# Entry of a two-engine layer norm: shared row statistics, first weight tiles in exchanged halves, and 22 products of ones

## The chip, the cores and the metric

The kernel runs on the 8 cores of one Trainium2 chip as one program. Each core has TensorE (matrix products), VectorE, ScalarE, GpSimd and SyncE (here the issuer of the weight DMAs), which work through their own instruction queues and meet through semaphores. The cores don't talk to each other: each computes the same keys and values for all 256 prompt rows, and its own 32 prompt rows and one sample stream of 16 rows for the rest. The metric is the device time in microseconds (us) of the slowest core. The profile numbers come from one profiled execution, read on its slowest core, number 3.

## The reference

One layer of a streaming encoder. What matters here is its entry:

```python
def layer_norm(x, g, b):
    xf = x.astype(jnp.float32)
    mu = jnp.mean(xf, axis=-1, keepdims=True)
    var = jnp.mean(jnp.square(xf - mu), axis=-1, keepdims=True)
    y = (xf - mu) * lax.rsqrt(var + LN_EPS) * g.astype(jnp.float32) + b.astype(jnp.float32)
...
    xp = layer_norm(x_prompt, ln_in_g, ln_in_b)
    xs = layer_norm(x_sample, ln_in_g, ln_in_b)
...
    proj = h @ w_in_l
```

`x` has rows of 2048 numbers (`D`). The projection `proj` gives queries, keys and values of two kinds of attention heads, and three narrow gate columns per head. Then come forgetting attention (8 heads), gated delta rule (8 heads), an output projection, a second layer norm, a SwiGLU network with 5632 inner columns, and a third layer norm.

## The kernel before

**Rows and their tiles.** A core reads 308 rows: two tiles of 128 prompt rows (t = 0, 1) and one of 52 rows (t = 2: 16 sample rows, its own 32, 4 more). They arrive in the order 2, 0, 1 (`X_ORDER`). In `entry_dve` VectorE does for each tile four `bn_stats`, one `bn_aggr`, an inverse root by nine small linked operations (`row_rsqrt`, `rsqrt`; `dve_link` makes each wait for the one before), and one scaling of 2048 columns. In `entry_pe` TensorE then transposes 16 column tiles k, three transposes each (128, 128 and 52 rows), into one of six PSUM banks. Tile k is evacuated with gain and bias into `xn`, odd k by VectorE, even k by ScalarE. For each quarter q (four tiles) ScalarE then rounds to a high part (`xs_hi`), VectorE subtracts for the low part (`xs_lo`, signal `xs_ready`), and each of them does its half of splitting one weight piece into `w_hi` and `w_lo`.

**Weights.** All weights come in pieces of 128 x 1024 float32 (512 KB), in one fixed order; piece g goes to a buffer `SLOT[g]`, at first one of the three buffers of `raw`, so its DMA waits until piece g - 3 has been split (`w_split`). ScalarE's half of the split is `split_act`, VectorE's is `split_dve`; both run four pieces ahead of TensorE (`SPLIT`). A key tile of 128 columns takes two pieces, one for the inner tiles k = 0 to 7 and one for k = 8 to 15; the order before is tile 0 first half, tile 0 second half, tile 1 first half, tile 1 second half. `kv_piece` runs three products per k (high x high, high x low, low x high), 24 in a piece.

**Around the pieces.** After each piece g each engine does its share of the steps listed for g, in the same order on each. After the last piece of a tile ScalarE evacuates it (`evac_tile_act`), behind its split of piece g + 4; VectorE convolves it (`conv_dve`), ScalarE takes a tanh, VectorE multiplies (`silu_dve`). `G_GATES` names the piece behind which the gate products stand: `gates_pe` runs 32 products for the 24 gate columns, waits for `gate_rows` (VectorE copies them out in `gates_dve`, which stands behind the convolution in its queue) and makes three small transposes. `tick_at(g)` gives the steps' number: tick 0 has the convolution of tile 0, tick 1 the prefix sums of the gates (`sums_pe`, line 701) and the first key transposes (`kturn_pe`).

**Further on.** 60 more pieces are key and value tiles. From the second block of queries on the pieces use 12 buffers, from the output projection on 19, whose first loads wait for the attention steps that free them.

## Time and profile before

| what | value |
|---|---|
| median of 3 runs | 908.54 us (906.46 to 909.36) |
| the profiled execution | 906.5 us, span 904.7 us |
| spans of the 8 cores | 899.3 to 904.7 us |
| TensorE busy | 761.6 us, 84% of the span |
| VectorE busy | 687.0 us, 76% |
| ScalarE busy | 514.1 us, 57% |
| DMA, mean over the span | 248 GB/s |
| the chain that ended last | DMA 37%, TensorE 35%, VectorE 21%, ScalarE 5% |

The span runs from the first to the last instruction on the core; the time of an execution holds a little more. Busy shares are means over stages with different limits, so they don't say what a change in one stage is worth. In the rows below, PE is TensorE's matmul part, DVE is VectorE, ACT ScalarE, POOL GpSimd, SP SyncE; `L582` is line 582 of the kernel before. A number in square brackets behind a row is idle time of the engine just before it, with what ended it. The column PEclk is the granted TensorE clock as a share of 2.4 GHz.

### The profile page before, as it was taken

Reading aid. Unit: us, or ns where it says so; the run is one execution under the profiler, and the core shown is the slowest. Engines: PE = TensorE matmul, PEld = TensorE weight load, DVE = VectorE, ACT = ScalarE, POOL = GpSimd, SP = SyncE. Lnnn points to the kernel's source line nnn. Section 1 sums busy time; section 2 is a strip of 40 time slices with the busy share of each in tenths; the row PEclk is TensorE's granted clock in tenths of the full one; section 3 lists DMA queues with packets and bytes.
Section 4 is the critical chain, followed back from the end, with each engine's and each line's share of the span. In section 5 each row is a group of like instructions: output and inputs, shape, how many; then the busy total and the mean of one; then the engine's idle time right before and its main releaser. Section 6 shows DMA issues by size and latency. Waiting matters only on the chain.

```text
span 904.7 us, 11290 instructions; the slowest of 8 cores (899.3 to 904.7 us)
## 1 busy us (share of the span) xinstructions
PE 761.6 (84%) x4226; PEld 600.5 (66%) x4226; DVE 687.0 (76%) x933; ACT 514.1 (57%) x694; POOL 37.1 (4%) x56
## 2 busy tenths in 40 slices
PE   0989999999999998988896998787878777777784
PEld 0689999999888997756674665455544554445452
DVE  7667788857994347465997998887888878777776
ACT  0646554532333444445784887676776766667673
POOL 1120100100000006000000000000000000000000
PEclk9999999999999998999996999999999999999999
DMA  9335644454663447796999999999999999999991
GB/s 247 107 117 143 181 143 138 143 159 133 176 189 100 139 126 241 249 313 213 285 344 327 341 322 342 324 338 328 339 329 335 330 332 333 332 325 339 319 344 53
DMA packets 61815, 224.27 MB, mean 248 GB/s; under 512 B 7229, under 2 KB 8029, under 8 KB 61197
## 3 DMA queue, kind: packets, MB, share of 16 engines
q1 hardware_dynamic: 60257, 218.52, 74.3%
q0 software_dynamic: 1504, 5.04, 2.0%
q8 instruction: 33, 0.54, 0.3%
q14 instruction: 21, 0.17, 0.1%
HBM read 219.78 MB, written 3.76 MB: 247 GB/s over the span
## 4 chain that ended last, share of the span: by engine, by line
DMA 37%; PE 35%; DVE 21%; ACT 5%; issue 2%; SPq 0%; ACTq 0%; DVEq 0%
PE bank L392 20%; DVE w_lo L370 12%; DMA raw<-in_w 9%; DMA region_ext<-in_w 6%; DMA region_x<-in_w 4%; DMA region_z<-in_w 4%; ACT w_hi L363 4%; PE bank L423 4%; DMA region_t<-in_w 4%; DMA S<-in_w 2%; DMA kc<-in_w 2%; DMA vcb<-in_w 2%; DMA region_vn<-in_w 2%; PE bank L950 1%; PE bank L966 1%
## 5 line engine op out<-in xcount | busy, mean ns | idle before, releaser
L370 DVE TENSOR_TENSOR w_lo<-raw,w_hi 128x1024 fp32r<-128x1024 f32 x146 | 177.3, 1225 | 99.7 <-ACT w_hi L363 98.9
L423 PE MATMUL bank<-w_hi,xst 128*128 128x512 f32 x448 | 198.7, 443 | 48.5 <-DVE w_lo L370 41.5
L363 ACT ACTIVATE w_hi<-raw 128x1024 fp32r<-128x1024 f32 x146 | 152.8, 1054 | 134.1 <-PE bank L392 67.2
L392 PE MATMUL bank<-xs,w_hi 128*128 128x272 f32 x1024 | 200.9, 295 | 1.4 <-DVE xs L628 0.7
L423 PE MATMUL bank<-w_lo,xst 128*128 128x512 f32 x448 | 180.0, 402 | 0.0
L423 PEld LDWEIGHTS bank<-w_hi,xst 128*128 128x128 f32 x448 | 86.5, 193 | 119.3 <-DVE w_lo L370 86.5
L392 PEld LDWEIGHTS bank<-xs,w_hi 128*128 128x128 f32 x1024 | 163.2, 191 | 2.4 <-DVE xs L628 0.9
L392 PE MATMUL bank<-xs,w_lo 128*128 128x272 f32 x512 | 149.2, 291 | 0.0
L423 PE MATMUL bank<-w_hi,xs 128*128 128x512 f32 x240 | 105.8, 441 | 27.5 <-DVE w_lo L370 23.6
L392 PEld LDWEIGHTS bank<-xs,w_lo 128*128 128x128 f32 x512 | 97.5, 190 | 0.0
L423 PE MATMUL bank<-w_lo,xs 128*128 128x512 f32 x240 | 97.0, 404 | 0.0
L423 PEld LDWEIGHTS bank<-w_lo,xst 128*128 128x128 f32 x448 | 86.9, 194 | 12.1
L423 PEld LDWEIGHTS bank<-w_hi,xs 128*128 128x128 f32 x240 | 46.7, 195 | 65.2 <-DVE w_lo L370 35.7
L370 DVE TENSOR_TENSOR w_lo<-region_ext,w_hi 128x1024 fp32r<-128x1024 f32 x60 | 72.4, 1223 | 16.4 <-ACT w_hi L363 15.8
L363 ACT ACTIVATE w_hi<-region_ext 128x1024 fp32r<-128x1024 f32 x60 | 62.8, 1056 | 27.0 <-DMA region_ext<-in_w 23.2
L423 PEld LDWEIGHTS bank<-w_lo,xs 128*128 128x128 f32 x240 | 46.9, 195 | 7.0
L370 DVE TENSOR_TENSOR w_lo<-region_vn,w_hi 128x1024 fp32r<-128x1024 f32 x34 | 41.4, 1224 | 10.2 <-ACT w_hi L363 9.7
L370 DVE TENSOR_TENSOR w_lo<-region_t,w_hi 128x1024 fp32r<-128x1024 f32 x35 | 42.4, 1222 | 6.4 <-ACT w_hi L363 5.6
L363 ACT ACTIVATE w_hi<-region_vn 128x1024 fp32r<-128x1024 f32 x34 | 35.8, 1057 | 17.2 <-DMA region_vn<-in_w 11.0
L363 ACT ACTIVATE w_hi<-region_t 128x1024 fp32r<-128x1024 f32 x35 | 36.8, 1057 | 11.6 <-DMA region_t<-in_w 9.5
L370 DVE TENSOR_TENSOR w_lo<-region_x,w_hi 128x1024 fp32r<-128x1024 f32 x30 | 36.5, 1224 | 6.8 <-ACT w_hi L363 6.3
L448 PEld LDWEIGHTS bank<-cn,region_a 128*128 128x128 f32 x272 | 34.9, 191 | 6.7 <-ACT region_a L442 4.4
(350 smaller groups left out, 974.5 us busy)
## 6 DMA issues: line engine op xcount, KB each, us to landing
raw<-in_w SPq DMA_DIRECT2D x146, 512.0 KB, 4.8
region_ext<-in_w SPq DMA_DIRECT2D x60, 512.0 KB, 19.1
region_t<-in_w SPq DMA_DIRECT2D x35, 512.0 KB, 18.9
region_vn<-in_w SPq DMA_DIRECT2D x34, 512.0 KB, 18.8
region_x<-in_w SPq DMA_DIRECT2D x30, 512.0 KB, 19.1
vcb<-in_w SPq DMA_DIRECT2D x18, 512.0 KB, 18.8
region_vm<-in_w SPq DMA_DIRECT2D x18, 512.0 KB, 18.6
region_z<-in_w SPq DMA_DIRECT2D x18, 512.0 KB, 18.9
```

What stands on the lines that cost most here:

```text
L363: nc.scalar.activation(w_hi[:, g % SPLIT, :], slots[SLOT[g]], ACT.Copy).then_inc(sem("w_high"), 1)
L370: nc.vector.tensor_tensor(w_lo[:, g % SPLIT, :], slots[SLOT[g]], w_hi[:, g % SPLIT, :], ALU.subtract)\
L392: last = nc.tensor.matmul(bank[tile % 2][:, 0:KV], w[:, g % SPLIT, c], x[:, k, :], start=(k == 0 and j == 0), stop=(k == KD - 1 and j == 2))
L423: last = nc.tensor.matmul(bank[b % 2][:, :], rows[:, k, :], w[:, g % SPLIT, c], start=(k == 0 and w is w_hi), stop=(g == LAST_PIECE[b] and ...
L448: last = nc.tensor.matmul(bank[b % 2][:, i * 96:(i + 1) * 96], ev(b)[:, i * P:(i + 1) * P], const("fold"), start=True, stop=True)
L950: last = nc.tensor.matmul(bank[2 + g][:, m * P:(m + 1) * P], a_tile(j), U[:, j, :], start=True, stop=True)
L966: last = nc.tensor.matmul(bank[2 + g][:, m * P:(m + 1) * P], T[:, j, :], Z[:, j, :], start=True, stop=True)
```

## The change

1. *Statistics.* VectorE keeps the statistics of tiles 2 and 0. ScalarE takes tile 1 in two passes over its 2048 columns, with an accumulated sum each: the sum, and the sum of squares around the mean. Then one chain of small operations on VectorE, three columns wide, gives the inverse roots of all three tiles. Unused numbers in it are set to 1.
2. *Scaling by quarters.* Rows are scaled 512 columns at a time, tiles 2 and 0 on VectorE and tile 1 on ScalarE: quarters 0 and 1 ahead of the evacuations, quarters 2 and 3 behind the first two quarters' high and low parts, where the splits of pieces 0 and 1 stood. Those two splits move ahead. A transpose of tile k waits only for its quarter.
3. *Halved first tiles.* Pieces 1 and 2 are exchanged, in the program and in memory: tile 0 first half, tile 1 first half, tile 0 second half, tile 1 second half. The transposes of k = 12 to 15 stand behind piece 0. `G_GATES` goes from 1 to 2, and tick 0 from behind piece 1 to behind piece 2; tick 1 stays behind piece 3.
4. *Products of ones.* TensorE begins with 22 products of a 128 x 128 tile of ones with itself in float32, into a bank that piece 0 overwrites.

The core of the diff:

```diff
+PIECE_OF[1], PIECE_OF[2] = PIECE_OF[2], PIECE_OF[1]
...
-G_GATES = 1
+G_GATES = 2
+WARM_UP = 22
...
-        def entry_pe(pe):
-
-            pe.wait_ge(sem("ident_in"), 16)
-            for t in X_ORDER:
-                pe.wait_ge(sem(f"row_scaled{t}"), 1)
-            for k in range(KD):
+        def turn_rows_pe(pe, tiles_of_k):
+
+            for k in tiles_of_k:
+                if k % 4 == 0:
+                    pe.wait_ge(sem("rows_scaled_dve"), k // 4 + 1)
+                    pe.wait_ge(sem("rows_scaled_act"), k // 4 + 1)
                 if k >= ENTRY_BANKS:
...
+        def entry_pe(pe):
+
+            pe.wait_ge(sem("ones_set"), 1)
+            for n in range(WARM_UP):
+                nc.tensor.matmul(bank[0][:, 0:P], ones, ones, start=True, stop=True)
+            pe.wait_ge(sem("ident_in"), 16)
+            turn_rows_pe(pe, range(0, 12))
...
+        def scale_rows_dve(dve, q):
+
+            for t in (2, 0):
+                n, c = ROWS[t], slice(q * CW, (q + 1) * CW)
+                last = nc.vector.tensor_scalar(x_rows[t][:, c], x_rows[t][:, c], row_mean[0:n, t, 0:1], row_rstd[0:n, 0, t:t + 1],
+                                               ALU.subtract, ALU.mult)
+            last.then_inc(sem("rows_scaled_dve"), 1)
...
+            dve_link(dve, last)
+            dve.wait_ge(sem("row_sums"), 1)
+            dve_link(dve, V.tensor_scalar(row_mean[:, 1, :], row_part[:, 1:3], 1.0 / D, None, ALU.mult))
+            y, x, tmp, shift = (row_rstd[:, j, :] for j in range(4))
+            dve_link(dve, V.tensor_scalar(x, row_mean[:, :, 1], 1e-5, None, ALU.add))
+            rsqrt(dve, y, x, tmp)
+            V.scalar_tensor_tensor(out=shift, in0=row_mean[:, :, 0], scalar=-1.0, in1=y, op0=ALU.mult, op1=ALU.mult)\
+                .then_inc(sem("row_rstd"), 1)
+            scale_rows_dve(dve, 0)
+            scale_rows_dve(dve, 1)
             dve.wait_ge(sem("vecs_in"), 16)
+            split_dve(dve, 0)
+            split_dve(dve, 1)
...
-                split_dve(dve, q)
+                if q < 2:
+                    scale_rows_dve(dve, q + 2)
+                else:
+                    split_dve(dve, q)
...
         def entry_act(act):
+
+            act.wait_ge(sem("x_in1"), 16)
+            total, square = row_part[:, 1:2], row_part[:, 2:3]
+            act_link(act, nc.scalar.activation(row_junk, x_rows[1], ACT.Copy, accum_out=total))
+            act_link(act, nc.scalar.activation(row_part[:, 0:1], total, ACT.Copy, scale=-1.0 / D))
+            nc.scalar.activation(row_junk, x_rows[1], ACT.Square, bias=row_part[:, 0:1], accum_out=square).then_inc(sem("row_sums"), 1)
+            split_act(act, 0)
+            split_act(act, 1)
+            act.wait_ge(sem("row_rstd"), 1)
+            scale_rows_act(act, 0)
+            scale_rows_act(act, 1)
             act.wait_ge(sem("vecs_in"), 16)
...
                 for g in range(PIECES):
                     kv_piece(pe, g) if PIECE_OF[g][0] else own_piece(pe, g)
+                    if g == 0:
+                        turn_rows_pe(pe, range(12, KD))
```

How it moves instructions, at three places. First the head of ScalarE's queue, before (`region_x` is `xn`, `xs` the high parts, `raw` a weight piece):

```order
L638 ACT_TABLE_LOAD [waits rows_turned]
L638 ACTIVATE region_x<-bank,vecs 128x308 [waits vecs_in]
L638 ACTIVATE region_x<-bank,vecs 128x308 [waits rows_turned]
L643 ACTIVATE xs<-region_x 128x1088 [waits xn_ready_dve,xn_ready_act]
L363 ACTIVATE w_hi<-raw 128x1024 [waits w_loaded0]
L638 ACTIVATE region_x<-bank,vecs 128x308 [waits rows_turned] x2
L643 ACTIVATE xs<-region_x 128x1088 [waits xn_ready_dve,xn_ready_act]
L363 ACTIVATE w_hi<-raw 128x1024 [waits w_loaded1]
```

and now (`region_t` is a scratch tile, `region_vn` holds the statistics, `region_ext` rows of tile 1):

```order
L668 ACT_TABLE_LOAD
L668 ACTIVATE region_t,region_vn<-region_ext 128x2048 [waits x_in1]
L669 ACTIVATE region_vn<-region_vn 128x1 [waits act_chain]
L670 ACTIVATE region_t,region_vn<-region_ext,region_vn 128x2048 [waits act_chain]
L366 ACTIVATE w_hi<-raw 128x1024 [waits w_loaded0]
L366 ACTIVATE w_hi<-raw 128x1024 [waits w_loaded1]
L622 ACTIVATE region_ext<-region_ext,region_vn 128x512 [waits row_rstd]
L622 ACTIVATE region_ext<-region_ext,region_vn 128x512
L680 ACTIVATE region_x<-bank,vecs 128x308 [waits rows_turned,vecs_in]
L680 ACTIVATE region_x<-bank,vecs 128x308 [waits rows_turned]
L685 ACTIVATE xs<-region_x 128x1088 [waits xn_ready_dve,xn_ready_act]
L622 ACTIVATE region_ext<-region_ext,region_vn 128x512
```

The table load no longer waits for a transpose; two passes, two splits and two scalings stand ahead of the first evacuation.

Second, TensorE where the transposes meet piece 0, before:

```order
L582 MATMUL bank<-cn,region_ext 128x128 [waits xn_ready_act]
L582 MATMUL bank<-cn,region_ext 128x128
L582 MATMUL bank<-cn,region_a 128x52
L582 MATMUL bank<-cn,region_ext 128x128 [waits xn_ready_dve]
L582 MATMUL bank<-cn,region_ext 128x128
L582 MATMUL bank<-cn,region_a 128x52
L392 MATMUL bank<-xs,w_hi 128x272 [waits xs_ready,w_split]
L392 MATMUL bank<-xs,w_hi 128x272
L392 MATMUL bank<-xs,w_lo 128x272
```

and now the end of piece 0, with the first of the four tiles behind it:

```order
L395 MATMUL bank<-xs,w_hi 128x272 x2
L395 MATMUL bank<-xs,w_lo 128x272
L585 MATMUL bank<-cn,region_ext 128x128 [waits xn_ready_act,rows_scaled_act,rows_scaled_dve]
L585 MATMUL bank<-cn,region_ext 128x128
L585 MATMUL bank<-cn,region_a 128x52
L585 MATMUL bank<-cn,region_ext 128x128 [waits xn_ready_dve]
```

then the last of them and the head of piece 1:

```order
L585 MATMUL bank<-cn,region_ext 128x128 [waits xn_ready_dve]
L585 MATMUL bank<-cn,region_ext 128x128
L585 MATMUL bank<-cn,region_a 128x52
L395 MATMUL bank<-xs,w_hi 128x272 [waits w_split]
```

Tiles 12 to 15 have gone behind piece 0, and piece 1 waits for its split but for no part of the rows.

Third, ScalarE from the gate weights (`xst<-dec`) to the tanh of tile 0 (`region_cv`), before:

```order
L646 ACTIVATE xst<-dec 128x16x24 [waits wg_in]
L363 ACTIVATE w_hi<-raw 128x1024 [waits w_used,w_loaded1]
L363 ACTIVATE w_hi<-raw 128x1024 [waits w_used,w_loaded2]
L1497 ACTIVATE region_ext<-bank 128x256 [waits w_used]
L1498 ACTIVATE region_ext<-bank 128x16
L791 ACTIVATE region_cv<-region_cv 128x275 [waits cv_ready]
L688 ACTIVATE dec<-alog 128x8 [waits small_in]
L690 ACTIVATE dec<-dec 128x48 [waits mag]
```

and now:

```order
L691 ACTIVATE xst<-dec 128x16x24 [waits wg_in]
L366 ACTIVATE w_hi<-raw 128x1024 [waits w_used,w_loaded1]
L366 ACTIVATE w_hi<-raw 128x1024 [waits w_used,w_loaded2]
L366 ACTIVATE w_hi<-raw 128x1024 [waits w_used,w_loaded0]
L1544 ACTIVATE region_ext<-bank 128x256 [waits w_used]
L1545 ACTIVATE region_ext<-bank 128x16
L836 ACTIVATE region_cv<-region_cv 128x275 [waits cv_ready]
L733 ACTIVATE dec<-alog 128x8 [waits small_in]
L735 ACTIVATE dec<-dec 128x48 [waits mag]
```

The evacuation of tile 0 (`region_ext<-bank`) stands behind three splits, the last of which waits for a third load of buffer 0 (`w_loaded0`), where it stood behind two.

## Rows read from the trace of the kernel before

**Rows 1.** The cores: span of core 3, the slowest, and its mean granted TensorE clock.
```profile
core 3: 904.7 us, clock 0.973
```

**Rows 2.** Two stretches: busy us of PE, PEld, DVE, ACT, POOL; then PEclk, DMA share, GB/s.
```profile
80.00:90.00 10.00, 10.00 (x82) 10.00 (x81) 7.12 (x12) 6.92 (x19) 0.00 (x0) 1.00 0.53 159
...
500.00:600.00 100.00, 86.35 (x357) 57.00 (x356) 88.50 (x88) 77.46 (x84) 0.00 (x0) 1.00 1.00 333
```

**Rows 3.** Timeline of VectorE, first 24 us: start, duration, line, output<-input, idle before.
```profile
5.95 2.46 DVE L614 BATCH_NORM_STATS2 region_vn<-region_a 52x6 f32<-52x512 f32 x4 [4.50 <-DMA region_a<-in_x]
...
21.78 0.16 DVE L354 SCALAR_TENSOR_TENSOR region_vn<-region_vn 128x1 f32<-128x1 f32 x1
...
21.98 1.34 DVE L618 TENSOR_SCALAR region_ext<-region_ext,region_vn 128x2048 f32<-128x2048 f32 x1
```

**Rows 4.** The DMAs of the two 128-row tiles: issue starts, and time to landing.
```profile
L466 SPq DMA_DIRECT2D region_ext<-in_x x2: 350/389/428, 1.7 to 2.1; - x2
...
DMA to landing us min/median/max: 9.0/11.2/13.4
```

**Rows 5.** The DMAs of weight pieces 0 and 1: issue starts, and time to landing.
```profile
L476 SPq DMA_DIRECT2D raw<-in_w x2: 832/948/1063, 3.6 to 4.7; - x2
...
DMA to landing us min/median/max: 15.2/15.8/16.4
```

**Rows 6.** The chain that ended last, in order of time: start, duration, what.
```profile
63.33 6.05 PE bank L392 x48
```

**Rows 7.** Timeline of TensorE, 23 to 64 us, columns as in rows 3.
```profile
23.47 0.66 PE L582 MATMUL bank<-cn,region_ext 128*128 128x128 f32 x2 [23.47 <-DVE region_ext L618]
...
37.79 0.82 PE L392 MATMUL bank<-xs,w_hi 128*128 128x272 f32 x2
...
38.64 0.65 PE L392 MATMUL bank<-xs,w_hi 128*128 128x272 f32 x2
...
39.32 0.65 PE L392 MATMUL bank<-xs,w_hi 128*128 128x272 f32 x2
...
40.84 0.41 PE L392 MATMUL bank<-xs,w_hi 128*128 128x272 f32 x2
...
46.60 4.17 PE L592 MATMUL bank<-xs,xst 128*48 128x272 f32 x32 [0.46 <-DVE xst L631]
...
52.99 0.39 PE L597 MATMUL bank<-cn,region_z 48*128 48x48 f32 x3 [2.21 <-DVE region_z L655]
...
60.98 0.32 PE L701 MATMUL bank<-region_vn,cn 128*128 128x56 f32 x2
...
62.91 0.42 PE L815 MATMUL bank<-cn,kc 128*128 128x128 f32 x2
```

**Rows 8.** Timeline of ScalarE, 24 to 75 us.
```profile
24.49 1.28 ACT L638 ACT_TABLE_LOAD   x1 [24.49 <-PE bank L582]
...
27.83 1.11 ACT L643 ACTIVATE xs<-region_x 128x1088 fp32r<-128x1088 f32 x1 [0.93 <-DVE region_x L624]
...
43.84 0.51 ACT L646 ACTIVATE xst<-dec 128x384 fp32r<-128x384 f32 x1
...
66.78 0.20 ACT L829 ACTIVATION_READ_ACCUMULATOR dec<-bank 128x1 f32 x1
```

**Rows 9.** Timeline of VectorE, 28 to 50 us.
```profile
28.98 1.29 DVE L628 TENSOR_TENSOR xs<-region_x,xs 128x1088 fp32r<-128x1088 f32 x1 [1.24 <-ACT xs L643]
...
31.32 1.10 DVE L624 TENSOR_SCALAR region_x<-bank,vecs 128x308 f32<-128x308 f32 x2
...
48.74 0.35 DVE L779 TENSOR_SCALAR region_cv<-region_ext,cw 128x275 f32<-128x275 f32 x1
```

**Rows 10.** A stretch behind the gate products, columns as in rows 2.
```profile
54.00:56.00 2.00, 2.00 (x11) 2.00 (x11) 0.65 (x2) 1.26 (x2) 0.42 (x1) 0.50 0.00 0
```

**Rows 11.** The page's DMA issues: count, KB each, median us to landing.
```profile
raw<-in_w SPq DMA_DIRECT2D x146, 512.0 KB, 4.8
```

**Rows 12.** The DMAs of weight pieces 6 and 7, issued at 44 to 48 us.
```profile
DMA to landing us min/median/max: 3.2/3.6/4.0
```

More of the change, by code:

```diff
@@ L305, in encoder_layer @@
         gate_rows = carve(region_z, 0, 3 * P)[0:48]
-        row_stats, row_mean, row_rstd = carve(region_vn, 0, 3, 4, 6), carve(region_vn, 72, 3, 2), carve(region_vn, 78, 3, 3)
+        row_stats, row_mean, row_rstd = carve(region_vn, 0, 3, 4, 6), carve(region_vn, 72, 3, 2), carve(region_vn, 78, 4, 3)
+        row_part, row_junk = carve(region_vn, 90, 3), carve(region_t, 0, D)
         hst = carve(of_xs, 0, KF, 2 * HALF)
@@ L598, in gates_pe, with scale_rows_act @@
             last.then_inc(sem("gates_ps"), 1)
-        def row_rsqrt(dve, t):
-            n = ROWS[t]
-            y, x, tmp = (row_rstd[0:n, t, j:j + 1] for j in range(3))
-            dve_link(dve, nc.vector.tensor_scalar(x, row_mean[0:n, t, 1:2], 1e-5, None, ALU.add))
-            rsqrt(dve, y, x, tmp)
+        def scale_rows_dve(dve, q):
[4 more added lines that the diff above has]
+            last.then_inc(sem("rows_scaled_dve"), 1)
+        def scale_rows_act(act, q):
+            c = slice(q * CW, (q + 1) * CW)
+            nc.scalar.activation(x_rows[1][:, c], x_rows[1][:, c], ACT.Identity, scale=row_rstd[:, 0, 1:2], bias=row_rstd[:, 3, 1:2])\
+                .then_inc(sem("rows_scaled_act"), 1)
         def entry_dve(dve):
@@ L609, in entry_dve @@
             V.memset(cv, 0.0)
-            for t in X_ORDER:
+            dve_link(dve, V.memset(row_mean, 1.0))
+            for t in (2, 0):
                 n = ROWS[t]
@@ L615, in entry_dve @@
                 dve_link(dve, last)
-                dve_link(dve, V.bn_aggr(row_mean[0:n, t, :], row_stats[0:n, t].rearrange("p j s -> p (j s)")))
-                row_rsqrt(dve, t)
-                V.tensor_scalar(x_rows[t], x_rows[t], row_mean[0:n, t, 0:1], row_rstd[0:n, t, 0:1], ALU.subtract, ALU.mult)\
-                    .then_inc(sem(f"row_scaled{t}"), 1)
+                last = V.bn_aggr(row_mean[0:n, t, :], row_stats[0:n, t].rearrange("p j s -> p (j s)"))
+            dve_link(dve, last)
[8 more added lines that the diff above has]
+            scale_rows_dve(dve, 1)
             dve.wait_ge(sem("vecs_in"), 16)
+            split_dve(dve, 0)
+            split_dve(dve, 1)
             for q in range(4):
@@ L643, in entry_act @@
                 nc.scalar.activation(xs_hi[:, k, :], xn[:, k, 0:KV], ACT.Copy).then_inc(sem("x_high"), 1)
-                split_act(act, q)
+                if q < 2:
+                    scale_rows_act(act, q + 2)
+                else:
+                    split_act(act, q)
             act.wait_ge(sem("wg_in"), 16)
@@ L1476, in tick_at @@
         def tick_at(g):
+            if g < 4:
+                return g - 2 if g >= 2 else None
             return g // 2 if g < 2 * TICKS and g % 2 else None
@@ L1736, in layout @@
     w = np.concatenate([m.reshape(-1, P, PW) for m in parts])
+    w[[1, 2]] = w[[2, 1]]
     wg = np.ascontiguousarray(np.concatenate([ff, ga, gb], 1).reshape(KD, P, 24).transpose(1, 0, 2))
```

## The prediction

> **What bounds the kernel now.** I read the spans first, for the core whose trace the rest is read from [rows 1], then two stretches of it [rows 2], then the timelines of the first 67 us engine by engine. The reader should see that TensorE is the limit early (busy all of 80 to 90 us while the DMA engines are at 0.53) and the weight stream late (DMA share 1.00 in 500 to 600 us). In between each engine waits for the one before it, and the late stream starts when buffers come free, so when the early work is done. Time saved before the first weight pieces are through should therefore reach the end one for one. The change touches only the first 61 us; the mark I follow is the end of piece 3, the start of the prefix sums at 60.98 us [rows 7].
>
> How those 61 us are spent: VectorE begins the statistics of the first row tile at 5.95 and ends the last scaling at 21.98 + 1.34 = 23.3 [rows 3]. The transposes run from 23.47 to 37.79, 14.3 us for 16 tiles of three, 0.90 each; then come pieces 0 and 1, the gate products at 46.60 (4.17 us), a wait of 2.21 us for the gate rows, and pieces 2 and 3 [rows 7].
>
> **The change part by part.** T0 is the moment at which the first transpose starts. The sum has two terms: T0, and the path from T0 to the end of piece 3, whose times are counted from T0.
>
> *Statistics.* VectorE keeps two tiles: the 52-row one from 5.95, 2.46, then a 128-row one at its landing (1.7 + 9.0 = 10.7), ready by 13.5 [rows 3, 4]. The third lands at 2.1 + 13.4 = 15.5 [rows 4] and goes to ScalarE in two passes of 2048 columns. No such pass is in the trace. 384 columns took 0.51 and 1088 took 1.11 [rows 8]; along that line 2048 take 1.9, with 0.1 for the accumulator and 0.2 for the small scaling between. Floor 1.11 a pass (length free beyond 1088), ceiling 2.2 and the full 0.20 of an accumulator read [rows 8]. Sums ready: 15.5 + 2.0 + 0.2 + 2.0 + 0.1 = 19.8. The table load of 1.28 us, which stood behind the first transpose [rows 8], now carries no wait and runs ahead of the landing: nothing. Then 11 linked small operations at 0.19 (21.78 to 21.98 is one with its link [rows 3]), 2.1: 21.9. The three chains of before have become one. ScalarE meanwhile splits pieces 0 and 1, landed at 3.6 + 15.2 = 18.8 and 4.7 + 16.4 = 21.1 [rows 5], and is done at 22.1. The first quarter of the rows: two VectorE scalings of 512 columns, 0.4 each (a quarter of 1.34 and some fixed part), one on ScalarE, 0.6. T0 = 22.8 against 23.47: **gain 0.6**. The landing of the third tile is on this path now, where VectorE's own work was. Bounds: gain 2.2, loss 0.6.
>
> *Products of ones.* 22 float32 products from about 1 us. Eighteen such products of fewer columns took 1.93 us between 60.98 and 62.91 [rows 7], 0.11 each; at 128 columns and the lower clock they can hardly cost over 0.5, so they are done by 12 at the latest, off the path. What they could leave behind is the clock. Matmul pairs of the pieces took 0.65 us at 38.64 and 0.41 at 40.84 [rows 7]: TensorE ran at 1.2 GHz until about 40 us and at 2.4 after, though the granted column shows 1.00 ahead of its first record. So 14.3 us of unbroken transposes did not raise it; 2.4 us of real products did. After the wait of 2.21 us that ended at 52.99 the granted clock was 0.50 [rows 7, 10]. Between the ones and T0 TensorE idles for 11 us or more, so I take the ones at nothing: the transposes start at the lower clock again, 0.90 each.
>
> The Trainium skill (TensorE: Matmul & The Clock Gate, "Part 4: PE-mode transpose") says that transposes do not count as activity for the clock; the trace agrees by the 14.3 us above. The same page ("Why this matters for your kernels") advises to warm up with matmuls first, and warns that a pause of some microseconds between bursts undoes it. By the advice this change would gain more, which is rival A; by the warning it gains nothing here, and the 0.50 behind the 2.21 us wait speaks for the warning.
>
> *Path from T0.* Eight transposes, 7.2. Tile 3 is turned at 3.6; evacuation 0.55 (1.10 for two [rows 9]), high part 1.11 [rows 8], low part 1.29 [rows 9], then the scaling of the third quarter 0.8, with gaps 7.6, so tile 8 waits 0.4. Twelve tiles: 7.6 + 3.6 = 11.2. The second quarter's low part, one round on (evacuations 1.1, high 1.2, low 1.2), is there at 11.1, so piece 0 starts at once.
> Piece 0: eight tiles at 0.38 (6.05 us for 16 [rows 6]) are 3.03; at the lower clock one takes 0.68 (38.64 to 39.32 [rows 7]). Before, the lower clock lasted 2.4 us of piece 0, which costs 1.1; other phases may make it 2.0, and a clock that never rises 2.4. I take 1.5: 15.7.
> Tiles 12 to 15 are turned behind it, now at the higher clock: a pair of 128-column transposes took 0.42 at 62.91 against 0.66 at 23.47 [rows 7], so 0.45 a tile, 1.8: 17.5. Bounds 1.5 and 3.6.
> Last quarter: evacuation 0.6, high 1.15, low 1.25, and 1.2 for VectorE's half of piece 3 with 0.1 of gaps: 21.8. TensorE runs pieces 1 and 2 meanwhile (the exchanged piece 1 needs only the first eight tiles), to 23.6, and the gates to 28. Its own work is no longer last there.
>
> *The gates, behind piece 2 now.* ScalarE's queue holds split 6 ahead of the evacuation of tile 0. Piece 6 reuses the buffer of piece 3, so its load starts at 21.8 and lands 3.2 to 4.0 later [rows 12]: 25.1. Before, split 5 stood there, and its weights were in. Then split 6, 1.05, and VectorE's half, 1.2: 27.35. From convolution to gate transposes went 52.99 - 48.74 = 4.2 [rows 7, 9]: 31.5. The transposes 0.4: piece 3 starts at 31.9. TensorE's wait is 3.5 us where it was 2.2. Piece 3 is 3.03, and again a stretch at the lower clock, 1.7 as before (the last gate transposes and two pieces of 3.03 took 60.98 - 52.99 = 7.99, 1.6 of it left): 36.6.
>
> *Sum.* 22.8 + 36.6 = 59.4 against 60.98: **gain about 1.5**, 0.6 of it by T0, the rest by transposes at the higher clock and shorter stalls, after the gates took 1.3 back. Behind that the order is the same on all engines. The profiled execution took 906.5 us, 1.8 beside its span of 904.7 [rows 1]; it would be 905.0. The median of the runs shown is 908.54, 2 above it, so I forecast 908.5 - 1.5 = **907.0 us**.
>
> **Rivals.**
> A. The ones work: the clock is up at T0 and the transposes take 0.45. For: TensorE does rise on products. Against: the pause of 11 us, where 2.2 sufficed. Then the rounds of VectorE and ScalarE (4.4 each with a scaling) bound, and the last low part comes at 18.3 instead of 20.6: 2.3 more, gain 3.8, 904.7.
> B. The slower side: the clock does not rise within piece 0, which is only 5.4 us long at the lower one and has transposes behind it, which do not raise it. Piece 0 costs 0.9 more and tiles 12 to 15 1.8 more: loss 1.2, 909.7. It decides at a rise later than about 5 us after piece 0 begins; before it came after 2.4. If the load of piece 6 also takes the page's median of 4.8 [rows 11] instead of 3.3, the gate wait adds 1.5.
> C. The gain is absorbed, by a stretch at the lower clock that falls elsewhere, or by a late stream that does not start earlier: 908.5. Against: that stream's start hangs on the work.
>
> **How the numbers follow.** Forecast 0.57, A 0.10, B 0.20, C 0.13. A measurement of this kernel tells 0.3% (2.7 us) from no change. The terms leave the forecast about 2 us each way, and the three runs shown spread by 3, so a fifth of it lies beyond 2.7 us of gain. Faster by over 0.3%: A and that fifth, 0.21. Slower: B with the dearer gate wait, and the tail of C, 0.09. Within: 0.70. The range reaches from beyond A to beyond B: 903.8 to 910.2; the forecast's own is 905 to 909.
>
> **What would show it.** First transpose at about 22.8, pairs of transposes at 0.66 until tile 11 (0.42 would be A). Piece 0 about 11.2 us later, tiles 12 to 15 at 0.45 each (0.90 is B). A wait of over 3 us ahead of the gate transposes, with ScalarE's split 6 waiting for a DMA. Prefix sums near 59.4. What would make me wrong most easily: ScalarE's two passes dearer, or a clock that keeps its level through the pause.

## The result, and the profile after

The changed kernel takes 911.9 us (median of 18 runs) where the kernel before takes 908.7 on the same chip: ratio 1.0037, 95% interval 1.0027 to 1.0048. It is slower by 3.4 us (the difference of the medians is 3.2). Some executions fall into a slower state of the chip (3 of these 18, at 945 to 952 us); ratios and intervals leave them out. The forecast was 907.0, the range ended at 910.2; the result lies beyond it.

The profiled execution took 913.2 us, its span is 911.4 on the slowest core, number 5. The page's first part, busy time of each engine, shows TensorE busier, 772.5 us where it was 761.6, though it does no more for the result than before: 7.6 us are the ones, and products at half clock count as longer busy.

```profile
span 911.4 us, 11376 instructions; the slowest of 8 cores (904.9 to 911.4 us)
## 1 busy us (share of the span) xinstructions
PE 772.5 (85%) x4270; PEld 613.1 (67%) x4270; DVE 682.9 (75%) x918; ACT 520.7 (57%) x703; POOL 35.7 (4%) x56
```

The same two stretches as in [rows 2], of core 5, show the same two limits, TensorE early and the DMA engines late:

```profile
80.00:90.00 10.00, 10.00 (x82) 10.00 (x81) 7.90 (x14) 6.02 (x20) 0.00 (x0) 1.00 0.52 160
500.00:600.00 100.00, 87.68 (x366) 59.12 (x364) 89.24 (x88) 78.11 (x86) 0.00 (x0) 0.99 1.00 333
```

So the difference must be sought ahead of 80 us. TensorE's timeline up to the prefix sums, columns as in [rows 7], with which it is to be compared:

```profile
1.00 7.60 PE L593 MATMUL bank<-ones 128*128 128x128 f32 x44 [1.00 <-POOL ones L501]
24.21 0.66 PE L585 MATMUL bank<-cn,region_ext 128*128 128x128 f32 x2 [15.61 <-DVE region_ext L615]
...
35.54 0.82 PE L395 MATMUL bank<-xs,w_hi 128*128 128x272 f32 x2
...
40.24 0.30 PE L395 MATMUL bank<-xs,w_lo 128*128 128x272 f32 x1
40.37 0.41 PE L395 MATMUL bank<-xs,w_hi 128*128 128x272 f32 x2
...
41.25 0.44 PE L585 MATMUL bank<-cn,region_ext 128*128 128x128 f32 x2
...
49.08 4.13 PE L603 MATMUL bank<-xs,xst 128*48 128x272 f32 x32
59.61 0.56 PE L608 MATMUL bank<-cn,region_z 48*128 48x48 f32 x3 [6.41 <-DVE region_z L700]
...
65.00 0.32 PE L746 MATMUL bank<-region_vn,cn 128*128 128x56 f32 x2
```

The last bracket answers to the 2.21 of [rows 7]: TensorE now waits 6.41 us for the gate rows. With that, the prefix sums (the mark of the prediction) start at 65.00. The other cores agree; from here on the marks are means over the 8 cores of one profiled execution, since single cores differ by 2 us and more:

| mean over the cores, us | before | after |
|---|---|---|
| first transpose (T0) | 23.92 | 23.81 |
| gate products start | 47.04 | 48.44 |
| wait ahead of the gate transposes | 2.21 | 6.32 |
| prefix sums start | 60.84 | 64.20 |
| VectorE's split of piece 20 starts | 106.4 | 109.7 |

The shift of 3.4 us at the prefix sums is still 3.3 us at the split of piece 20, and the medians differ by 3.2. It stays to the end, as the prediction said a shift would, with the other sign.

Why the wait is 6.41 is read from three more timelines of core 5. ScalarE first (the tile's evacuation is L1544, the tanh L836):

```profile
51.57 1.06 ACT L366 ACTIVATE w_hi<-raw 128x1024 fp32r<-128x1024 f32 x1 [3.47 <-DMA raw<-in_w]
52.54 0.36 ACT L1544 ACTIVATE region_ext<-bank 128x256 f32<-128x256 f32 x1
...
58.06 0.43 ACT L836 ACTIVATE region_cv<-region_cv 128x275 f32<-128x275 f32 x1 [5.08 <-DVE region_cv L826]
```

VectorE (L373 its half of a split, L824 and L826 the convolution, L699 the first gate row copy):

```profile
46.09 1.85 DVE L373 TENSOR_TENSOR w_lo<-raw,w_hi 128x1024 fp32r<-128x1024 f32 x1
...
52.67 1.23 DVE L373 TENSOR_TENSOR w_lo<-raw,w_hi 128x1024 fp32r<-128x1024 f32 x1 [2.00 <-ACT w_hi L366]
53.81 0.98 DVE L824 TENSOR_SCALAR region_cv<-region_ext,cw 128x275 f32<-128x275 f32 x1
54.82 3.20 DVE L826 SCALAR_TENSOR_TENSOR region_cv<-region_ext,cw,region_cv 128x275 f32<-128x275 f32 x3
...
58.95 0.41 DVE L699 COPY region_z<-bank 48x256 f32<-48x256 f32 x1
```

and GpSimd, which copies the own rows and then, once the gate products are done, prepares the sample stream:

```profile
44.90 1.96 POOL L514 COPY xo<-region_x 128x768 f32<-128x768 f32 x1 [1.47 <-ACT xs L685]
...
53.67 0.96 POOL L519 CAST xst<-region_x 128x832 fp32r<-128x832 f32 x1
54.72 1.93 POOL L521 TENSOR_TENSOR xst<-region_x,xst 128x832 fp32r<-128x832 f32 x1
```

Two things add up. Split 6, ahead of the evacuation, waits 3.47 us for its DMA. And the convolution, so late, falls beside GpSimd's work: its first operation takes 0.98 us (0.35 in [rows 9]), its last three take 3.20, one of them 2.12, which ends at 56.9, just behind GpSimd's operation (54.72 + 1.93 = 56.65). In the kernel before the last three took 1.59 and were over when GpSimd began; only the operation L802 behind them met GpSimd's cast, and took 0.85 where the same one takes 0.17 in the changed kernel. There, the timeline of core 0 has on VectorE:

```profile
48.81 1.59 DVE L781 SCALAR_TENSOR_TENSOR region_cv<-region_ext,cw,region_cv 128x275 f32<-128x275 f32 x3
50.90 0.43 DVE L800 SCALAR_TENSOR_TENSOR kc<-region_cv 128x256 f32<-128x256 f32 x1 [0.50 <-ACT region_cv L791]
51.24 0.85 DVE L802 SCALAR_TENSOR_TENSOR ks<-region_cv 128x16 f32<-128x16 f32 x1
```

and on GpSimd:

```profile
50.53 0.46 POOL L515 MEMSET xst<- 128x192 f32 x2 [4.95 <-PE bank L592]
50.94 1.12 POOL L516 CAST xst<-region_x 128x832 fp32r<-128x832 f32 x1
```

Last, the granted clock behind the pause (columns as in [rows 2]), which answers to [rows 10]:

```profile
56.00:58.00 2.00, 0.00 (x0) 0.00 (x0) 1.93 (x3) 0.00 (x0) 0.64 (x1) 0.83 0.45 182
58.00:60.00 2.00, 0.39 (x3) 0.39 (x3) 1.06 (x5) 0.53 (x2) 0.00 (x0) 0.50 0.00 0
60.00:62.00 2.00, 2.00 (x10) 1.91 (x10) 0.85 (x4) 0.79 (x2) 0.00 (x0) 0.50 0.04 8
62.00:64.00 2.00, 2.00 (x11) 2.00 (x10) 0.80 (x5) 1.97 (x3) 0.00 (x0) 0.50 0.00 0
```

The clock is at 1.2 GHz for 6.8 us, on all 8 cores. In the kernel before such a stretch was 3.4 us, on 5 of them.

The books, in means over the cores: the gate products start 1.4 later, the wait is 4.1 longer, so the gate transposes come 5.5 later; one piece fewer follows (-3.0), at a clock that costs 0.9 more; in sum 3.4.

### The profile page after: what moved, and what is told of

It reads as the page before. It is cut to its first block, busy times and chain, and to the rows that moved or that the text cites. A ratio compares the mean times of both kernels' runs of the same rounds, so it can differ in the third digit from the quotient of the medians.

```text
span 911.4 us, 11376 instructions; the slowest of 8 cores (904.9 to 911.4 us)
## 1 busy us (share of the span) xinstructions
PE 772.5 (85%) x4270; PEld 613.1 (67%) x4270; DVE 682.9 (75%) x918; ACT 520.7 (57%) x703; POOL 35.7 (4%) x56
## 4 chain that ended last, share of the span: by engine, by line
DMA 39%; PE 36%; DVE 17%; ACT 5%; issue 2%; SPq 0%; ACTq 0%; DVEq 0%
PE bank L395 20%; DMA raw<-in_w 11%; DVE w_lo L373 10%; DMA region_x<-in_w 8%; DMA region_ext<-in_w 8%; DMA region_t<-in_w 4%; ACT w_hi L366 4%; PE bank L426 4%; DMA vcb<-in_w 2%; DMA kc<-in_w 2%; DMA region_vn<-in_w 2%; DMA region_ext<-in_x 2%; PE bank L995 1%; PE bank L1011 1%; PE bank L585 1%
## 5 line engine op out<-in xcount | busy, mean ns | idle before, releaser
L373 DVE TENSOR_TENSOR w_lo<-raw,w_hi 128x1024 fp32r<-128x1024 f32 x146 | 177.2, 1225 | 99.0 <-ACT w_hi L366 98.4
L373 DVE TENSOR_TENSOR w_lo<-region_ext,w_hi 128x1024 fp32r<-128x1024 f32 x60 | 72.5, 1223 | 14.4 <-ACT w_hi L366 13.1
L373 DVE TENSOR_TENSOR w_lo<-region_vn,w_hi 128x1024 fp32r<-128x1024 f32 x34 | 41.4, 1224 | 9.4 <-ACT w_hi L366 9.0
L373 DVE TENSOR_TENSOR w_lo<-region_t,w_hi 128x1024 fp32r<-128x1024 f32 x35 | 42.4, 1222 | 6.8 <-ACT w_hi L366 6.1
L366 ACT ACTIVATE w_hi<-region_t 128x1024 fp32r<-128x1024 f32 x35 | 36.8, 1056 | 12.8 <-DMA region_t<-in_w 11.2
L373 DVE TENSOR_TENSOR w_lo<-region_x,w_hi 128x1024 fp32r<-128x1024 f32 x30 | 36.5, 1224 | 9.4 <-ACT w_hi L366 9.4
L451 PEld LDWEIGHTS bank<-cn,region_a 128*128 128x128 f32 x272 | 37.5, 204 | 7.3 <-ACT region_a L445 5.1
```

The source lines that it names most:

```text
L366: nc.scalar.activation(w_hi[:, g % SPLIT, :], slots[SLOT[g]], ACT.Copy).then_inc(sem("w_high"), 1)
L373: nc.vector.tensor_tensor(w_lo[:, g % SPLIT, :], slots[SLOT[g]], w_hi[:, g % SPLIT, :], ALU.subtract)\
L451: last = nc.tensor.matmul(bank[b % 2][:, i * 96:(i + 1) * 96], ev(b)[:, i * P:(i + 1) * P], const("fold"), start=True, stop=True)
```

## The experiments

Twelve kernels, each measured against the kernel before. The marks are those of the table above; "split 20" is VectorE's split of piece 20.

| kernel | ratio to before, interval | gates start | gate wait | split 20 |
|---|---|---|---|---|
| before | 1 | 47.04 | 2.21 | 106.4 |
| changed | 1.0037 (1.0027 to 1.0048) | 48.44 | 6.32 | 109.7 |
| e1_no_ones | 1.0035 (1.0020 to 1.0050) | 48.14 | 6.27 | 109.4 |
| e2_pool_late | 1.0012 (0.9999 to 1.0024) | 48.27 | 4.83 | 108.6 |
| e3_split_late | 1.0008 (0.9995 to 1.0020) | 48.33 | 0.96 | 108.3 |
| e4_both | 1.0022 (1.0009 to 1.0034) | 48.31 | 0.96 | 107.8 |
| e5_no_exchange | 1.0022 (1.0012 to 1.0032) | 47.20 | 4.03 | 109.4 |
| e6_sums_later | 0.9977 (0.9964 to 0.9990) | 48.38 | 0.96 | 106.0 |
| e7_sums_no_ones | 0.9981 (0.9965 to 0.9997) | 48.42 | 0.96 | 106.8 |
| e8_before_repaired | 0.9976 (0.9962 to 0.9990) | 47.34 | 0.81 | 105.6 |
| e9_before_low_late | 0.9970 (0.9957 to 0.9984) | 47.13 | 0.80 | 104.1 |
| e10_changed_low_late | 0.9964 (0.9952 to 0.9976) | 48.34 | 0.95 | 104.0 |
| e11_no_exchange_repaired | 0.9977 (0.9965 to 0.9989) | 47.34 | 0.80 | 105.5 |
| e12_before_gate_weights_first | 0.9960 (0.9944 to 0.9976) | 46.73 | 1.06 | 103.9 |

**The ones alone.** Edit, on the changed kernel:

```diff
-            pe.wait_ge(sem("ones_set"), 1)
-            for n in range(WARM_UP):
-                nc.tensor.matmul(bank[0][:, 0:P], ones, ones, start=True, stop=True)
```

> The changed kernel without the 22 products of ones. Theory Q (queues and port: the loss sits in the wait for the gate rows, because the convolution starts late behind split 6 and then runs at half speed beside GpSimd's work): wait before the gate transposes stays at 6.2 us +- 0.5, first transpose unmoved within 0.3 us, time as the changed kernel within 1 us, ratio to the kernel before 1.0037 +- 0.0012. Rival C (clock: the ones set the phase or length of the later stretches at half clock, 6.8 us now where 3.4 stood): half clock behind the gates is 3.4 us again and the ratio falls to 1.002 or less. Rival W (the ones do pay): slower by over 1.5 us, ratio 1.0055 or more.

Measured: 1.0035 where the changed kernel has 1.0037. The ones neither help nor harm by what these intervals show. The first transpose starts 0.36 us earlier than in the changed kernel, a little more than the 0.3 allowed for: the two kernels without ones (this one and e7_sums_no_ones) start the transposes at 23.5, the eight with the new entry and the ones at 23.7. Why stays open. Why they don't help is in the granted clock of the changed kernel around their end at 8.60, core 5:

```profile
8.00:10.00 2.00, 0.60 (x6) 0.41 (x4) 1.37 (x3) 0.00 (x0) 0.00 (x0) 1.00 1.01 326
...
12.00:14.00 2.00, 0.00 (x0) 0.00 (x0) 1.53 (x4) 0.00 (x0) 0.00 (x0) 0.73 0.89 235
14.00:16.00 2.00, 0.00 (x0) 0.00 (x0) 0.00 (x0) 0.00 (x0) 0.00 (x0) 0.50 1.01 317
...
38.00:40.00 2.00, 2.00 (x10) 2.00 (x10) 1.39 (x2) 1.53 (x2) 0.00 (x0) 0.50 0.00 0
40.00:42.00 2.00, 2.00 (x14) 1.55 (x13) 1.12 (x2) 0.61 (x1) 0.00 (x0) 0.94 0.01 2
```

They did raise the clock, and it fell again while TensorE waited for the rows, 10 us before the first transpose (24.21). Neither the 12 tiles of transposes nor most of piece 0 brought it back before 40.24.

**GpSimd out of the way.** On the changed kernel, GpSimd's stream work also waits for the convolution (`cv_ready`):

```diff
             pool.wait_ge(sem("gates_ps"), 1)
+            pool.wait_ge(sem("cv_ready"), 1)
```

> The changed kernel, with GpSimd's work on the own stream (two memsets, a cast, a subtraction into xst) waiting for the convolution of tile 0 as well as for the gate products. Theory Q: the four convolution operations take 2.0 us instead of 4.2, the gate wait falls from 6.4 to about 4.2, prefix sums 2.2 us earlier, time 909.6, ratio 1.0013. Rival (the operations are slow for a reason of their own, such as the tile just written by ScalarE or the DMA of weights at the time): they stay at 4.2 and the ratio at 1.0037. Rival C: a shorter wait but the half clock eats it, ratio 1.003.

Measured: 1.0012, gate wait 4.83 (1.5 less; 2.2 less was expected). The convolution runs free and takes 2.0 us, in the timeline of VectorE, core 5 (here its lines are one further down), but the small operation behind it now meets GpSimd's cast, as in the kernel before, and loses 0.7:

```profile
51.17 0.35 DVE L825 TENSOR_SCALAR region_cv<-region_ext,cw 128x275 f32<-128x275 f32 x1
51.56 1.59 DVE L827 SCALAR_TENSOR_TENSOR region_cv<-region_ext,cw,region_cv 128x275 f32<-128x275 f32 x3
...
53.99 0.84 DVE L848 SCALAR_TENSOR_TENSOR ks<-region_cv 128x16 f32<-128x16 f32 x1
```

From the convolution's start to the gate transposes it is 4.25 us here and in the kernel before, 5.77 in the changed kernel (means over the cores). So GpSimd's share of the extra 4.1 us is 1.5; the rest, 2.6, is the later start of the convolution behind split 6 and its loading weights.

**Split 6 behind the gate steps.** On ScalarE, and the same on VectorE:

```diff
-                    split_act(act, g + SPLIT)
+                    if g != G_GATES:
+                        split_act(act, g + SPLIT)
...
                         gates_act(act)
+                        split_act(act, g + SPLIT)
```

> The changed kernel, with both halves of split 6 placed behind the gate steps, so that the evacuation and convolution of tile 0 no longer stand behind a weight piece that is still loading. Theory Q: the convolution starts at about 50.7 instead of 53.8 us and ends before GpSimd's work gets in its way, 2.0 us long; gate wait about 1.8 us instead of 6.4; prefix sums near 60.3 instead of 64.2 (mean of cores); time 907.5, ratio 0.9985, faster than before. Rival C: the wait shrinks but the time falls by under 2 us, ratio 1.0015 or more. Rival: split 6 is then missed by piece 6 or the next load, which returns the gain: a new wait of TensorE before piece 6, ratio 1.002.

> Both edits of the two kernels before this one together. Theory Q: with the convolution already ahead of GpSimd's work the second edit finds little left: within 0.7 us of the version with split 6 moved alone (907.5), ratio 0.9985 +- 0.001. If the collision still hits the operations between convolution and gate rows, up to 1 us better, ratio 0.9975.

Measured: 1.0008 and 1.0022, both short of the gain expected. The gate wait fell to 0.96, the prefix sums started at 59.5, 1.3 us ahead of the kernel before, and yet split 20 was 1.9 and 1.4 us behind it. TensorE's timeline, core 0 of e3_split_late, shows what took the place of the wait:

```profile
59.32 0.43 PE L746 MATMUL bank<-region_vn,cn 128*128 128x56 f32 x2 [2.51 <-DVE region_vn L725]
```

and a stretch behind it the granted clock, 0.50 (columns as in [rows 2]):

```profile
62.00:64.00 2.00, 2.00 (x10) 2.00 (x11) 1.93 (x4) 0.00 (x0) 0.00 (x0) 0.50 0.68 178
```

The gate chain (gate rows, transposes, two exponential steps between VectorE and ScalarE) now is last, TensorE waits 2.51 us for it at the prefix sums, and a stretch at 1.2 GHz follows there instead. GpSimd has a part in this wait too. VectorE's scaling of 24 gate columns, a step of this chain, runs beside GpSimd's subtraction, on core 0 of e3_split_late:

```profile
54.17 1.53 DVE L708 TENSOR_SCALAR dec<-dec 128x24 f32<-128x24 f32 x1
```

It takes 0.17 us where GpSimd is silent (shown below). Between e3 and e4 the intervals overlap; that e4 has the higher ratio with the earlier split 20 is not explained.

**The rest without the exchange.** The changed kernel with pieces 1 and 2, the transposes, `G_GATES` and tick 0 as before:

```diff
-PIECE_OF[1], PIECE_OF[2] = PIECE_OF[2], PIECE_OF[1]
...
-G_GATES = 2
+G_GATES = 1
...
-            turn_rows_pe(pe, range(0, 12))
+            turn_rows_pe(pe, range(0, KD))
```

> The changed kernel with its third part undone: pieces 1 and 2 in the old order, all 16 tiles transposed ahead of piece 0, the gate products behind piece 1 and tick 0 with them. The shared statistics, the scaling by quarters and the ones stay. Theory (the loss lies where the gate products, the convolution and split 6 now stand): the gate wait is back near 2.2 us (6.3 in the changed kernel, mean over the cores), the prefix sums start about 0.5 us earlier than in the kernel before (60.8, mean over the cores), so near 60.3, and the ratio to the kernel before is 0.999 (0.998 to 1.001). Rival (the statistics on ScalarE or the scaling by quarters between the rounds of evacuation lose it): sums at 63 or later, ratio 1.003 or more.

Measured: 1.0022, against the theory as I had put it: the loss does not hang on the exchange. The gate wait is 4.03 with the old order too. Again a row of VectorE's timeline, core 5:

```profile
51.85 1.90 DVE L846 SCALAR_TENSOR_TENSOR ks<-region_cv 128x16 f32<-128x16 f32 x1
```

ends with one of GpSimd's:

```profile
51.74 1.99 POOL L520 TENSOR_TENSOR xst<-region_x,xst 128x832 fp32r<-128x832 f32 x1
```

Split 5 waits for TensorE to finish piece 1. In the kernel before that was at 46.6, 0.5 us ahead of the gate products (means over the cores); now piece 1 ends at 47.4, as they begin, so split 5 and the convolution are later, and the small operations behind the convolution (the one of 16 columns above) slide into GpSimd's work. The run e11 below moves split 5 and tests this. The first transpose is 0.4 earlier, but the scalings between the evacuations stretch the transposes: 15.8 us from the first to piece 0, where they took 14.3. The gate products start no earlier than before, 47.20.

**Both pauses removed.** e3_split_late with TensorE's prefix sums behind piece 4; the same without ones; and both moves in the kernel before, there with split 5:

```diff
-                steps = {T_SUMS: sums_pe, T_KS0: ks0_pe, T_V0: v0_pe, T_V1: v1_pe, T_V1B: v1b_pe, T_STATE: state_pe,
+                steps = {T_KS0: ks0_pe, T_V0: v0_pe, T_V1: v1_pe, T_V1B: v1b_pe, T_STATE: state_pe,
...
+                    if g == 4:
+                        sums_pe(pe)
```

> The changed kernel with split 6 moved behind the gate steps on both engines (as in e3_split_late) and TensorE's prefix sums moved from behind piece 3 to behind piece 4. e3_split_late reached its prefix sums 1.3 us before the kernel before, but TensorE waited 2.5 us there for the gate chain of VectorE and ScalarE, and the granted clock was 0.50 for 6.8 us behind it; by the split of piece 20 the 1.3 us had become a loss of 1.9. Theory (that second pause is what eats the gain): no pause ahead of the sums, no stretch at 0.50 behind them, VectorE's split of piece 20 near 104 (108.3 in e3_split_late, 106.4 in the kernel before), and a ratio of 0.997 (0.995 to 0.999). Rival (another step of VectorE or ScalarE is equally late, such as the key transposes or the splits, and takes the wait over): split of piece 20 at 107 or later, ratio 1.000 or more.

> e6_sums_later without the 22 products of ones. Theory (the ones do nothing, also where the later waits are gone): the ratio of e6_sums_later, within 0.0012 of it, and the first transpose within 0.3 us of it. Rival (they hold the clock up for part of the transposes or of piece 0, hidden so far behind the gate wait): slower than e6_sums_later by 0.002 or more.

> The kernel before, with no part of the change, but with the same two moves as e6_sums_later: split 5 behind the gate steps on both engines and TensorE's prefix sums behind piece 4. Theory (the two moves take out the gate wait and its stretch at half clock, whichever kernel they are put in): the gate wait falls from 2.2 to about 1 us and the stretch at 0.50 behind it goes or shrinks, ratio 0.998 (0.9965 to 0.9995), and e6_sums_later stands no more than 0.0015 below it, which is then all that the change itself is worth. Rival (the moves help only because the change has brought pieces 1 and 2 forward): ratio 1.000 or more here, 0.997 in e6_sums_later.

Measured: 0.9977, 0.9981 and 0.9976. The same two moves bring either kernel to the same time; between the two with the waits gone lies 0.0001, with intervals of 0.0013 to each side. In part the expectation missed: a pause of about 2.7 us is left in e6, one step on, ahead of the first key transposes behind piece 5, with a stretch at half clock on 3 of the 8 cores. The rows of TensorE on core 5, first of e6_sums_later:

```profile
68.44 0.44 PE L860 MATMUL bank<-cn,kc 128*128 128x128 f32 x2 [2.74 <-DVE ks L847]
```

then of e8_before_repaired:

```profile
68.40 0.44 PE L815 MATMUL bank<-cn,kc 128*128 128x128 f32 x2 [1.01 <-DVE ks L802]
```

This pair is the answer to where the change's gain went. TensorE reaches the prefix sums 1.9 us earlier in e6 (60.14 against 62.04, means over the cores), waits 1.7 longer here, and goes on at the same time (68.08 against 68.24, means over the cores), since the chain of VectorE and ScalarE decides. It begins with the gate products, which the change puts one piece further on, 1.0 later (48.38 against 47.34), with one split fewer queued behind.

**The chain shortened.** If that chain decides, then 1.5 us less in it must be about 1.5 us for either kernel. In e8_before_repaired GpSimd held a step of it, VectorE's timeline on core 5:

```profile
53.17 0.23 DVE L661 TENSOR_TENSOR dec<-dec,bank 128x72 f32<-128x72 f32 x1
53.44 1.69 DVE L663 TENSOR_SCALAR dec<-dec 128x24 f32<-128x24 f32 x1
55.16 0.21 DVE L664 SCALAR_TENSOR_TENSOR dec<-dec 128x48 f32<-128x48 f32 x1
57.23 0.21 DVE L667 SCALAR_TENSOR_TENSOR dec<-dec 128x48 f32<-128x48 f32 x1 [1.86 <-ACT dec L691]
```

beside GpSimd's

```profile
53.11 1.98 POOL L518 TENSOR_TENSOR xst<-region_x,xst 128x832 fp32r<-128x832 f32 x1
```

The edit moves that operation into VectorE's idle 1.86 us; e9_before_low_late also has the prefix sums back behind piece 3, e10_changed_low_late is e6_sums_later with the line:

```diff
             pool.wait_ge(sem("xst_high"), 1)
+            pool.wait_ge(sem("mag"), 1)
```

> The kernel before with split 5 behind the gate steps (as in e8_before_repaired), TensorE's prefix sums in their old place behind piece 3, and the third of GpSimd's stream operations (the low parts of the sample stream, 1.95 us) waiting for VectorE's signal mag. In e8_before_repaired that operation ran beside VectorE's scaling of 24 gate columns, which took 1.69 us there where 0.18 is the time of its neighbours; behind mag VectorE waits 1.86 us for ScalarE anyway. Theory (GpSimd's operation holds VectorE's for as long as both run): the scaling takes 0.2 to 0.5, the gate chain ends 1.3 us earlier, TensorE does not wait for it, the first key transposes behind piece 5 start near 67.0 (68.4 in e8_before_repaired), ratio 0.9963 (0.9950 to 0.9978). Rival (the hold only moves to the next VectorE operation, or the chain was not what bounded): ratio 0.9976 or more.

> e6_sums_later (the changed kernel with both moves) with the same third GpSimd operation waiting for mag. Theory (the gate chain of VectorE and ScalarE bounds, and the change brings its start no earlier: gate products at 48.4 here and 47.3 in e8_before_repaired, with one split fewer queued behind): the gain of e9_before_low_late again, first key transposes behind piece 5 near 67.2, ratio 0.9965 (0.995 to 0.998), within 0.0015 of e9_before_low_late. Rival (TensorE, which has 1.9 us less to do at the prefix sums, decides once the chain is shorter): 0.002 or more below e9_before_low_late.

Measured: 0.9970 and 0.9964. The step of 1.69 us takes 0.17, VectorE's timeline of e9_before_low_late, core 5:

```profile
52.47 0.17 DVE L664 TENSOR_SCALAR dec<-dec 128x24 f32<-128x24 f32 x1
52.68 0.21 DVE L665 SCALAR_TENSOR_TENSOR dec<-dec 128x48 f32<-128x48 f32 x1
54.76 0.32 DVE L668 SCALAR_TENSOR_TENSOR dec<-dec 128x48 f32<-128x48 f32 x1 [1.87 <-ACT dec L692]
```

The first key transposes behind piece 5 start 1.4 us earlier in both pairs, at 66.8 in e9 and 66.7 in e10 (means over the cores). Split 20 moves 1.5 us forward from e8 to e9 and 2.0 from e6 to e10, to 104.1 and 104.0: equal again, with and without the change. From e6 to e10 nothing but the place of GpSimd's operation differs; e9 has its prefix sums in another place than e8 as well. The ratios, whose intervals overlap in both pairs, would not show this alone.

**The rest of the change, repaired.** e5_no_exchange with split 5 behind the gate steps and the prefix sums behind piece 4, the edits shown above:

> e5_no_exchange (shared statistics, scaling by quarters and ones, old order of the pieces, 1.0022) with split 5 behind the gate steps and the prefix sums behind piece 4. Theory (its loss came from split 5, which TensorE releases at the end of piece 1 and which now pushes the convolution into GpSimd's stream work, gate wait 4.0 us): gate wait near 0.8, no stretch at 0.50 behind it, ratio 0.9976 (0.9964 to 0.9990), as e8_before_repaired. Rival (the scalings of quarters 2 and 3 between the evacuations cost by themselves): 0.999 or more.

Measured: 0.9977, gate wait 0.80, no stretch at 0.50 behind it. The gate wait of e5, and with it the loss, came from the place of split 5; the shared statistics and the scaling by quarters gain or lose nothing that these intervals show (e8 has 0.9976).

**One step further.** e9_before_low_late with the gate weights ahead of split 3, on VectorE and likewise on ScalarE:

```diff
-                split_dve(dve, q)
+                if q < 3:
+                    split_dve(dve, q)
...
             V.tensor_tensor(wgs[:, :, 24:48], wg, wgs[:, :, 0:24], ALU.subtract).then_inc(sem("wgs_ready"), 1)
+            split_dve(dve, 3)
```

> e9_before_low_late with the gate weights' high and low parts ahead of split 3 on ScalarE and VectorE. TensorE waits 0.47 us for them ahead of the gate products in the kernel before. Theory (everything behind the gate products follows their start): gate products 0.4 us earlier than in e9_before_low_late, ratio 0.0004 lower. Rival (the split that now comes later delays the convolution into the gate rows): no earlier gate transposes, ratio the same or higher.

Measured: 0.9960, median 904.9 us. The gate products start 0.4 earlier, the gate transposes 0.2 (51.93 against 52.11). It is the lowest ratio of all, 4.3 us under the median of the kernel before, and contains nothing of the change; from e9 it cannot be told apart by these intervals.

## Why the prediction was wrong

**The place where the shift counts: right for this kernel, not in general.** A shift at the prefix sums reached the end about one for one in the changed kernel. In e3 and e4 it did not: they start the sums 1.3 us ahead of the kernel before and end behind it (1.0008 and 1.0022). Over all kernels split 20 and the ratio go together only to some 2 us: e6 and e8 gain 2.1 us (0.0023 of 908.7) with a split 20 that is 0.4 and 0.8 ahead. What gave them the rest stays open.

**T0: half right.** Predicted gain 0.6. The mean moved from 23.92 to 23.81; over all eight kernels with the new entry and the ones it is 23.7, over four with the old entry 24.1, so 0.4. On core 5 the third tile's first pass began at 16.59, not 15.5, and its two passes took 1.91 and 2.00 where I had 2.0 each; the first two scalings took 0.53 each on VectorE and 0.82 on ScalarE, where I had 0.4 and 0.6.

**The ones at nothing: right**, by e1 and e7, and for the reason given, the pause. Rival A is out: transposes at 0.66 to 0.69 a pair to tile 11. The advice that it leaned on, to warm up first, stands in the Trainium skill (TensorE: Matmul & The Clock Gate, "Why this matters for your kernels") in a row on benchmarking a matmul. The row on pauses is the one that fits, and the trace agrees: granted 1.00 behind the ones and 0.50 before the rows came.

**Piece 0 and tiles 12 to 15: under-sized.** On core 5 piece 0 began 11.3 us after T0 (11.2 predicted), took 5.2 instead of 4.5, with the clock up only in its last half microsecond; the tiles took 0.56 each instead of 0.45. Rival B's transposes at half clock did not come, but 1.1 us of its price did. Gate products: 1.4 later than before, where I had 0.2 earlier.

**The gate wait: the step that failed.** "TensorE's wait is 3.5 us where it was 2.2" measured 6.3. The mechanism named, split 6 waiting for a DMA, is in the rows and is the larger part: e3 takes it out and leaves 0.96, though it also brings the convolution ahead of GpSimd's work. The size was wrong in two terms. Split 3, which frees the buffer, ended 23.7 us after T0 and not at 21.8 (46.09 + 1.85 - 24.21). 0.6 of that is a split of 1.85 us where 1.22 is usual; it ran beside GpSimd's copy of 44.90, and the kernel before has the same 1.85 in its timeline. The other 1.2 or so is piece 0 and the tiles, which had not ended at 17.5 but at 18.7 (42.93 - 24.21). And the 4.2 us from convolution to gate transposes took 5.8 (59.61 - 53.81). They were taken over from a place where GpSimd held only one small operation, for 0.7 us, and none of the convolution; e2 prices the difference at 1.5. So on core 5 the convolution starts 2.3 us later than in the sum (53.81 - 24.21 = 29.6, not 27.35), the way from it is 1.6 longer, and TensorE, itself late, comes 1.0 later to the wait (29.0, not 28): 2.9 more than 3.5. The sum had no term for GpSimd at all: I had moved the convolution past the start of its work without asking what else runs there.

The Trainium skill (SBUF — State Buffer, "Who interferes with whom") says that a VectorE operation with two SBUF inputs contends with a GpSimd operation that reads SBUF, that a `tensor_scalar`, which has one, can contend too if its operands meet certain conditions, and that whichever issues first has the shared ports for its whole instruction while the other fully blocks. The trace agrees where GpSimd was first, with ends within 0.05 us: 51.85 + 1.90 = 53.75 against 51.74 + 1.99 = 53.73 in e5 (two inputs), 53.44 + 1.69 = 55.13 against 53.11 + 1.98 = 55.09 in e8 (a `tensor_scalar`); the operation of 2.12 us in the changed kernel ends 0.3 behind GpSimd's. Where VectorE was first, by 0.04 us in the kernel before, it kept its 0.43 and GpSimd's cast took 1.12 where it takes 0.88 in e8, so 0.24 longer.

With the 1.5 us of e2 as GpSimd's price, the forecast would have been 908.5, no change. The other 3.4 us of the miss are the late split 3 and gate products above, and the clock below.

**The clock behind the gates.** Predicted to cost 1.7, "as before" (the rows give 1.5: 7.99 - 0.39 - 6.06). From the gate transposes to the prefix sums it cost about 1.9 (5.3 us for transposes and one piece at 3.43 of work), but on all cores, where the kernel before paid it on five of them. I had read core 3, which did pay.

**The mark itself.** The deeper fault shows only with the waits gone. I followed TensorE and priced what it does ahead of the sums. e3 and e4 are nearly the case that I forecast, the sums 1.3 us earlier (1.5 forecast), and they gained nothing. For the sums need the gate chain, so the start of the gate products and the length of the chain decide, and the change moves the gate products behind one more piece. Even without the gate wait it won nothing that shows: e6 against e8 is 0.0001, e10 against e9 -0.0006, with intervals of 0.0012 to 0.0014 to each side for every ratio. The forecast 1.5 us (0.0017) would hardly stand out of these intervals; what speaks against them are the marks, the first key transposes and split 20, equal within 0.4 us in both pairs.

## What to carry to other kernels

When a step is moved, ask of each engine's queue what runs there at the new time, and of GpSimd first: here an operation of 2 us on it held a VectorE operation of 0.2 us on the critical chain, and moved into a wait of VectorE's it cost 0.1. Follow the chain that the next join needs, not the engine that is busiest: work taken off TensorE is given back at the join if another engine's chain sets it. And measure a change of order also on top of a version in which the known waits are gone; the loss of 0.0037 here lay in the waits, and with the waits gone no gain of the change was left to see.

## What the hardware showed unexpectedly

- A VectorE scaling of 24 columns took 1.69 us beside GpSimd's subtraction and 0.17 without it; GpSimd's subtraction itself took 1.93 to 2.01 in all runs.
- 22 float32 products of 128 columns took 7.60 us, 0.35 each on the mean: 0.43 each up to 6.1 us, 0.22 from there. The granted clock was 1.00 right behind them, 0.73 in the stretch 12 to 14 us and 0.50 from 14 on, with TensorE idle since 8.60.
- Transposes kept TensorE busy all of 28 to 30 us at a granted 0.50, where the kernel before shows 1.00 ahead of its first record of the clock: the pace, 0.66 for a pair, tells the level there, the column doesn't.
